# GpSimd makes two of the five weight sums in the last seven branch groups of a Strassen-Winograd decoder block

## Chip, cores and metric

One Trainium2 chip, all 8 cores, the same program on each with its own 1024 tokens (the weights are the same for all). The metric is the device time of the slowest core in microseconds.

## Reference

A decoder block with x of 2 x 4096 tokens by 4096 channels: RMSNorm, a wide input projection, two mixers (a causal multi-scale pool and a gated short convolution, both 2048 wide), per-channel sigmoid gates, an output projection with residual, and a last RMSNorm.

```python
h = rmsnorm(x, norm_w)
u_p, z_p, u_c, b_c, c_c, z_c, g_logit = split(h @ w_in)
y_pool = causal_multiscale_pool(u_p, pool_w, pool_scale) * silu(z_p)
y_conv = causal_gated_shortconv(u_c, b_c, c_c, conv_w, conv_b) * silu(z_c)
br = einsum('bsnc,ncd->bsnd', stack([y_pool, y_conv], 2), w_branch)
gates = sigmoid(g_logit.reshape(b, s, 2, d) + gate_b)
x = x + sum(gates * br, axis=2) @ w_out
return rmsnorm(x, final_norm_w)
```

## The kernel before

**Products.** Each product of activations and weights is cut into 2 x 2 blocks and computed with seven block products in the place of eight (Winograd's form of Strassen). The tokens of a core are two halves of 512 columns, the channels of the output two chunks of 128, and the depth two halves. A *group* `g` is one pair of output chunks: it takes four raw weight blocks (`"11"`, `"12"`, `"21"`, `"22"`), five sums of them, and seven products in the order M3, M1, M5, M7, M4, M6, M2. There are 129 groups in the list `GROUPS`. Groups 81 to 112 are the branch groups, `("br", n)` with n = 0 to 31, so n = 25 to 31 are the groups 106 to 112. Groups 113 to 118 are half products of the output projection (`wl`, `wh`), 119 to 128 whole ones (`wo`). A branch group has half the depth: its blocks have 1024 columns, and each product is 8 matmuls of 128x128 by 512.

**VectorE (DVE)** makes the five sums of a group in bf16: T3 = 12 - 22 and T1 = 11 + 22 (`sums_first`), T4 = 21 - 11 (`sum_t4`), T7 = 21 + 22 (`sum_t7`) and T6 = 11 + 12 (`sum_t6`). The first three go to three shared places, T7 and T6 are written in place over the raw blocks `"21"` and `"12"`. Each shared place is free again when the product of the group before has read it. VectorE also combines the seven products into the four quadrants of the output (`c12`, `c11`, `c21_c22`: six instructions of 512 columns that each read one PSUM bank; the first of the last three writes d1 and is line 918) and does what follows on them.

**VectorE's order** is written by hand. In the iteration of group g: `c21_c22(g-1)`, `first_use(g-1)`, `c12(g)`, `second_use(g-1)`, `sums_first(g+1)`, `c11(g)`, `sum_t4(g+1)`, and for groups without a halo `sum_t7(g+1)`, `sum_t6(g+1)`. For a branch group `first_use` is `br_gate`: four products with the gates. For a group of the second branch (br = 1) four additions of the first branch's held product and five sums of the merged quadrants follow. The order of the branch groups is: n = 0 to 4 the first branch of five chunks, then eleven pairs (first branch, second branch), then n = 27 to 31 the second branch of the same five chunks. So up to n = 26 a heavy and a light `br_gate` take turns, and from n = 27 on all five are heavy.

**TensorE (PE)** runs the products in the order of the groups. Before M3 of group g it waits for T3 of g, before M7 for T7, before M6 for T6. Its matmuls are line 480.

**GpSimd (POOL)** has only DMA issues in its queue. `weights_in(g, which)` waits until the product that last read the place is done (`BEFORE[g]` is g - 4 for the branch groups) and issues the load of one block. The order is `"22"` and `"21"` after M7, `"12"` after M6, `"11"` after M2.

**SyncE (SP)** issues the other transfers of this stretch in one queue: a branch group of the second branch sends its raw sums away (`raw_away`, line 1390), and two places for gates and held products are filled again (`place_back`, lines 1343, 1346 and 1347; 1 MB each). At n = 25 and at n = 31 it also loads the merged tiles for the output projection (lines 1406 and 1426).

`ACC` and `RS` are two f32 tensors of 1024 columns: the squares of the first norm, and its per-token factors, which the last group before the branch groups reads last (`scaled`).

Of the kernel before, what the change touches and what calls it, by code (L numbers as in the profile page):

```python
# [7 lines left out]
BF16 = mybir.dt.bfloat16  # L8
AF = mybir.ActivationFunctionType
ALU = mybir.AluOpType  # L10
# [4 lines left out]
T = 2 * TH  # L15
# [27 lines left out]
M3, M1, M5, M7, M4, M6, M2 = range(7)  # L43
NT = 7
# [14 lines left out]
NA = len(GROUPS)  # L59
# [33 lines left out]
NG = len(GROUPS)  # L93
# [7 lines left out]
PLACE, TURN, BEFORE = [], [], []  # L101
# [15 lines left out]
SCALED_BEFORE = [0]  # L117
# [15 lines left out]
RAW = {"22": 0, "21": 1, "12": 2, "11": 3}  # L133
RAW_ORDER = ("22", "21", "12", "11")
# [5 lines left out]
STAGE_FROM = 4  # L140


def staged_at(g):
    return STAGED[3 * (g - STAGE_FROM) // 2:3 * (g + 1 - STAGE_FROM) // 2] if g >= STAGE_FROM else []


def has_halo(g):
    return GROUPS[g][0] in HALO_KINDS


def build_program():
# [22 lines left out]
    with es:  # L174
# [12 lines left out]
        ACC = sbuf("ACC", T, F32)  # L187
        RS = sbuf("RS", T, F32)
# [11 lines left out]
        def semaphores(names):  # L200
            return [semaphore(n) for n in names.split()]
# [8 lines left out]
            "zp_silu zc_silu y_scaled gate_sig x_squared xh_squared hrs_root rs_root h_copied first_sig first_copied")  # L210
        xn_squared, frs_root = semaphores("xn_squared frs_root")

        t3_made, t1_made, t7_made, t4_made, t6_made = semaphores("t3_made t1_made t7_made t4_made t6_made")
        c12_made, d2_made, c11_made, c21_made, d1_made, c22_made = semaphores(
            "c12_made d2_made c11_made c21_made d1_made c22_made")
        ones_set, inv_min, inv_set, acc_made, hacc_made, mean_made, rs_made = semaphores(
# [10 lines left out]
        w_in = [semaphore(f"w{i}") for i in range(16)]  # L227
# [38 lines left out]
        def raw(g, which, cols):  # L266
            at = (4 * (PLACE[g] // 2) + RAW[which]) * WSLOT + PLACE[g] % 2 * 1024
            return WR[:, at:at + cols]

        def shared(i, cols):  # L270
            return WR[:, (8 + i) * WSLOT:(8 + i) * WSLOT + cols]

        def wcols(g):
            return 1024 if GROUPS[g][0] in HALF_KINDS else 2048

        def weights(g, m):
            n = wcols(g)
            return {M3: shared(0, n), M1: shared(1, n), M4: shared(2, n), M5: raw(g, "22", n), M7: raw(g, "21", n),
                    M6: raw(g, "12", n), M2: raw(g, "11", n)}[m]

# [142 lines left out]
        def tensor_program(t):  # L423
# [94 lines left out]
            for g in range(NG):  # L518
                halo = has_halo(g)
                if halo:  # L520
                    if g == 1:
                        t.wait_ge(hh_made, 1)
                    t.wait_ge(d2_made, g)
                    if HALOS_BEFORE[g]:
                        t.wait_ge(hb_copied, HALOS_BEFORE[g])
                    for which in RAW_ORDER:
                        loaded(g, which)
                elif g >= 1 and has_halo(g - 1):
                    t.wait_ge(hb_copied, HALOS_BEFORE[g])
                t.wait_ge(t3_made, g + 1)  # L530
                bank_free(g, "A")
                product(g, M3, "A", True, ("21", 0, True, pe_h21) if halo else None)
                t.wait_ge(t1_made, g + 1)
                bank_free(g, "C")
                product(g, M1, "C", True, ("11", 0, False, None) if halo else None)
                if g == 0:
                    t.wait_ge(acc_made, 32)
                    for th in range(2):
                        t.wait_ge(first_copied, FIRST_OUT.index(6 + th) + 1)
                        t.matmul(ps[6 + th][:, 0:TH], ones, ACC[:, th * TH:(th + 1) * TH], start=True,  # L540
                                 stop=True).then_inc(pe_sums, 1)
                loaded(g, "22")
                bank_free(g, "B")
                if g >= 1 and has_halo(g - 1):
                    t.wait_ge(hb_copied, HALOS_BEFORE[g])
                product(g, M5, "B", True, ("12", 1, True, pe_h12) if halo else None)
                t.wait_ge(t7_made, g + 1)
                t.wait_ge(s1_copied, g + 1)
                product(g, M7, "C", False, ("22", 1, False, pe_halo) if halo else None)
                t.wait_ge(t4_made, g + 1)  # L550
                bank_free(g, "D")
                product(g, M4, "D", True)
                t.wait_ge(t6_made, g + 1)
                t.wait_ge(s3_copied, g + 1)
                product(g, M6, "A", False)
                loaded(g, "11")
                t.wait_ge(s4_copied, g + 1)
                product(g, M2, "D", True)

                kind, n = GROUPS[g]  # L560
                if kind == "zp":

                    t.wait_ge(pw_in, 16 * (n // 2 + 1))
                    t.wait_ge(pl_fixed, 4 * (n // 2 + 1))
                    for i, name in enumerate("BCDA"):
                        ch, th = i // 2, i % 2
                        t.wait_ge({"A": c22_made, "B": d2_made, "C": c11_made, "D": c21_made}[name], g + 1)
                        col = (n % 2 + 2 * ch) * 512
                        for kc in range(4):
                            ins = t.matmul(bank(g, name)[:, 0:TH], PW[:, col + kc * 128:col + (kc + 1) * 128],  # L570
                                           PL[:, kc * T + th * TH:kc * T + (th + 1) * TH],
                                           start=kc == 0, stop=kc == 3)
                        ins.then_inc(pe_mix, 1)
# [236 lines left out]
        def vector_program(v):  # L810
# [406 lines left out]
            for g in range(NG):  # L1217
                if g:
                    c21_c22(g - 1)
                if has_halo(g):  # L1220
                    sum_t7(g)
                if g:
                    first_use(g - 1)
                if g == 1:
                    sum_t6(g)
                    sums_first(g + 1)
                c12(g)
                if g == 0:
                    factors()
                if has_halo(g) and g > 1 and not wide_pool(g - 1):  # L1230
                    sum_t6(g)
                if g:
                    second_use(g - 1)
                if g + 1 < NG and g != 1 and not (g and wide_pool(g - 1)):
                    sums_first(g + 1)
                c11(g)
                if g + 1 < NG:
                    sum_t4(g + 1)
                    if not has_halo(g + 1):
                        sum_t7(g + 1)  # L1240
                        sum_t6(g + 1)
                if GROUPS[g] == ("br", 0):
                    v.memset(ones2, 1.0).then_inc(ones_set, 1)
# [203 lines left out]
        def gpsimd_program(p):  # L1447
            def weights_in(g, which):
                kind, n = GROUPS[g]
                block_no = {"11": 0, "12": 1, "21": 2, "22": 3}[which]  # L1450
                if kind == "br":
                    src = wbs_d[n][block_no]
                elif kind in ("wl", "wh"):
                    src = wos_d[n][block_no]
                elif kind == "wo":
                    src = wo_d[n][block_no]
                elif kind in ("gl", "gh"):
                    src = ws_d[n - 29][block_no]
                else:
                    src = win_d[WIN_INDEX[kind, n]][block_no]  # L1460
                if kind in ("gl", "wl"):
                    src = src[:, 0:1024]
                elif kind in ("gh", "wh"):
                    src = src[:, 1024:2048]
                if g < 2:
                    p.wait_ge(pe_first, 2 * (4 * g + RAW[which] + 1))
                else:
                    after = {"22": M7, "21": M7, "12": M6, "11": M2}[which]
                    p.wait_ge(pe_prod, NT * BEFORE[g] + after + 1)
                p.dma_start(out=raw(g, which, wcols(g)), in_=src, max_dma_last_dim=8192).then_inc(  # L1470
                    w_in[4 * PLACE[g] + RAW[which]], 16)
# [19 lines left out]
                    weights_in(g, which)  # L1491
            p.wait_ge(pe_sums, 2)
            p.dma_start(out=PW[:, :], in_=pw_d[0], max_dma_last_dim=8192).then_inc(pw_in, 16)
            for g in range(2, NG):
                if GROUPS[g] == ("gl", 29):
                    p.wait_ge(staged, 16 * len(STAGED))
                for which in RAW_ORDER:
                    weights_in(g, which)
                for name, n, part in staged_at(g):
                    stage(name, n, part)  # L1500
                kind, n = GROUPS[g]
                if kind == "up" and n % 2 == 0:
                    p.wait_ge(pe_mix, 4 * n)
                    p.dma_start(out=PW[:, :], in_=pw_d[n // 2], max_dma_last_dim=8192).then_inc(pw_in, 16)
# [146 lines left out]
```

## Time and profile before

| | us |
|---|---|
| median of 3 runs | 2918.26 (2917.87 to 2986.99) |
| the profiled execution's own time | 2901.53 |
| its span, slowest core (core 0) | 2900.0 |
| spans of the 8 cores | 2892.6 to 2900.0 |
| busy in the span: PE, DVE, ACT, POOL | 2794.9, 1897.3, 517.4, 369.2 |
| mean granted TensorE clock by core | 0.990 to 0.992 |

All times inside the kernel are microseconds from the start of the span of core 0. The median is 16.7 above the profiled execution's own time, and the own time 1.5 above the span. PE is busy for 96% of the span; for a change to the sums what counts is the few places where PE is not busy, and which engine or transfer ended those waits.

### The profile page before, as it was taken

How to read it: one execution, taken by the hardware profiler on the slowest of the kernel's cores; microseconds unless marked ns; L12 is line 12 of the kernel's file. 1: busy time of each engine (PE TensorE's matmuls, PEld its weight loads, DVE VectorE, ACT ScalarE, POOL GpSimd, SP SyncE). 2: the span in 40 equal slices, each digit the busy share in tenths (PEclk: the TensorE clock that was granted, in tenths of full speed). 3: DMA queues.
4: the chain of work that ended last, by engine and by line, in shares of the span. 5: the costliest groups of instructions: out<-in, count | busy, mean ns of one | idle time of the engine just before them, and what ended most of it. 6: DMA issues, size and time to landing. Idle time of an engine off the chain costs nothing.

```text
span 2900.0 us, 40127 instructions; the slowest of 8 cores (2892.6 to 2900.0 us)
## 1 busy us (share of the span) xinstructions
PE 2794.9 (96%) x14210; PEld 1305.4 (45%) x14492; DVE 1897.3 (65%) x2555; ACT 517.4 (18%) x752; POOL 369.2 (13%) x685
## 2 busy tenths in 40 slices
PE   6899999999999999999999999999999999999994
PEld 2344444444444444444444444444444444444454
DVE  7765666655685666746654444445889999866637
ACT  7411111111101111011111111111211111222221
POOL 0101111111110111111111111102111111100031
PEclk9999999999999999999999999999999999999997
DMA  9868677777878778586888999855976669787799
GB/s 265 172 106 147 116 132 130 122 143 126 133 119 142 120 130 136 95 150 116 136 155 153 178 150 177 153 131 166 306 237 223 221 219 299 214 197 174 183 307 307
DMA packets 173472, 499.25 MB, mean 172 GB/s; under 512 B 14944, under 2 KB 75744, under 8 KB 160096
## 3 DMA queue, kind: packets, MB, share of 16 engines
q0 software_dynamic: 85904, 307.28, 59.4%
q1 hardware_dynamic: 87376, 189.40, 19.1%
q8 instruction: 122, 2.00, 0.3%
q14 instruction: 70, 0.57, 0.1%
HBM read 638.57 MB, written 147.46 MB: 271 GB/s over the span
## 4 chain that ended last, share of the span: by engine, by line
PE 87%; DVE 5%; DMA 3%; issue 2%; SPq 1%; another core or an unknown queue 0%; ACT 0%; DVEq 0%; POOL 0%; ACTq 0%; POOLq 0%
PE ps L480 84%; PE ps L591 2%; DMA BIG<-x 2%; DVE BIG L812 2%; DVE BIG L818 1%; PE ps L570 1%; PE ps L475 1%; DMA PW<-gate_hold 1%; SPq L1313 1%; DVE WR L812 0%; DMA WR<-win 0%; DVE WR L815 0%; DMA raw_hold<-PW 0%; SPq L1346 0%
## 5 line engine op out<-in xcount | busy, mean ns | idle before, releaser
L480 PE MATMUL ps<-BIG,WR 128*128 128x512 bf16 x11713 | 2617.6, 379 | 27.2 <-DVE WR L815 11.2
L480 PEld LDWEIGHTS ps<-BIG,WR 128*128 128x128 bf16 x11984 | 1168.5, 98 | 1437.4 <-issue 30.5
L812 DVE TENSOR_TENSOR WR<-WR 128x2048 bf16<-128x2048 bf16 (+1 forms) x387 | 392.3, 1036 | 45.6 <-PE ps L475 43.6
L1470 POOL DMA_DIRECT2D WR<-win x300 | 159.2, 533 | 1648.4 <-PE ps L480 1543.4
L812 DVE TENSOR_TENSOR BIG<-ps,SV 128x512 f32<-128x512 f32 x292 | 194.5, 686 | 225.4 <-PE ps L480 203.1
L815 DVE TENSOR_TENSOR WR<-WR 128x2048 bf16<-128x2048 bf16 (+1 forms) x258 | 266.8, 1034 | 1.7 <-DMA WR<-win 1.6
L475 PE MATMUL ps<-hh,WR 128*128 128x16 bf16 x1536 | 261.4, 170 | 6.3 <-DVE SV L910 2.0
L757 ACT ACTIVATE SV<-ps 128x512 f32<-128x512 f32 x129 | 77.0, 597 | 1051.1 <-PE ps L480 998.3
L910 DVE TENSOR_TENSOR SV<-SV,ps 128x512 f32<-128x512 f32 x129 | 88.5, 686 | 266.9 <-ACT SV L785 266.4
L785 ACT ACTIVATE SV<-ps 128x512 f32<-128x512 f32 x129 | 77.0, 597 | 709.4 <-PE ps L480 674.9
L918 DVE TENSOR_TENSOR SV<-SV,ps 128x512 f32<-128x512 f32 x129 | 88.3, 684 | 166.9 <-PE ps L480 160.4
L812 DVE TENSOR_TENSOR SV<-ps,SV 128x512 f32<-128x512 f32 x204 | 135.7, 686 | 67.8 <-PE ps L480 55.9
L818 DVE TENSOR_TENSOR BIG<-BIG,RS 128x1024 f32<-128x1024 f32 x148 | 174.6, 1221 | 5.9 <-DVE BIG L812 0.5
L475 PEld LDWEIGHTS ps<-hh,WR 128*128 128x128 bf16 x1536 | 146.6, 95 | 5.2 <-issue 2.5
L759 ACT ACTIVATE SV<-ps 128x512 f32<-128x512 f32 x129 | 77.0, 597 | 302.8 <-PE ps L480 288.3
L1470 POOL DMA_DIRECT2D WR<-wbr_half x128 | 68.4, 536 | 318.4 <-PE ps L480 288.9
L501 PE MATMUL ps<-BIG,WR 128*128 128x512 bf16 x251 | 59.7, 391 | 23.0 <-ACT BIG L655 22.7
L812 DVE TENSOR_TENSOR BIG<-BIG 128x512 bf16<-128x512 bf16 (+3 forms) x97 | 70.6, 757 | 15.6 <-ACT BIG L655 10.0
L591 PE MATMUL ps<-BIG,WR 128*128 128x256 bf16 (+1 forms) x524 | 77.0, 308 | 0.2
L818 DVE TENSOR_TENSOR BIG<-BIG,SV 128x512 f32<-128x512 f32 (+1 forms) x109 | 75.7, 756 | 1.7
L996 DVE SCALAR_TENSOR_TENSOR STG<-ps,prm_sb,BIG 128x512 bf16<-128x512 f32 x32 | 21.8, 744 | 75.0 <-ACT BIG L712 63.6
L591 PEld LDWEIGHTS ps<-BIG,WR 128*128 128x128 bf16 x528 | 51.7, 98 | 25.6 <-issue 0.6
(120 smaller groups left out, 1000.1 us busy)
## 6 DMA issues: line engine op xcount, KB each, us to landing
WR<-win POOLq DMA_DIRECT2D x300, 512.0 KB, 7.4
wbr_half<-wbr POOLq DMA_DIRECT2D x64, 512.0 KB, 11.2
WR<-wbr_half POOLq DMA_DIRECT2D x128, 256.0 KB, 6.0
gate_hold<-BIG SPq DMA_DIRECT2D x27, 1024.0 KB, 5.4
BIG<-x SPq DMA_DIRECT2D x26, 1024.0 KB, 19.2
WR<-wo POOLq DMA_DIRECT2D x40, 512.0 KB, 9.7
BIG<-gate_hold SPq DMA_DIRECT2D x17, 1024.0 KB, 11.4
ys_hold<-STG SPq DMA_DIRECT2D x16, 896.0 KB, 14.3
```

What stands on the lines that cost most here:

```text
L475: h = t.matmul(halo_bank(g)[:, ch * HALO:(ch + 1) * HALO], raw(g, which, 2048)[:, k * 128:(k + 1) * 128], hh[:, hk * HALO:(hk + 1) * HALO] ...
L480: ins = t.matmul(bank(g, name)[:, 0:TH], w[:, k * 128:(k + 1) * 128], operand(g, m, k), start=fresh and k == 0, stop=k == K - 1, skip_grou ...
L591: ins = t.matmul(dir_bank(f, r, ch)[:, 0:hi - lo], w[:, k * 128:(k + 1) * 128], tile(k, at)[:, lo % TH:lo % TH + hi - lo], start=half == 0 ...
L757: a.activation(out=S3[i], in_=bank(g, "A")[:, 0:TH], func=AF.Copy).then_inc(s3_copied, 1)
L759: a.activation(out=S1[i], in_=bank(g, "C")[:, 0:TH], func=AF.Copy).then_inc(s1_copied, 1)
L785: a.activation(out=S4[i], in_=bank(g, "D")[:, 0:TH], func=AF.Copy).then_inc(s4_copied, 1)
L812: return v.tensor_tensor(out=out, in0=in0, in1=in1, op=ALU.add)
L815: return v.tensor_tensor(out=out, in0=in0, in1=in1, op=ALU.subtract)
L818: return v.tensor_tensor(out=out, in0=in0, in1=in1, op=ALU.mult)
L910: v.tensor_tensor(out=D2, in0=S4[g % 2], in1=bank(g, "B")[:, 0:TH], op=ALU.subtract).then_inc(d2_made, 1)
L918: v.tensor_tensor(out=S1[g % 2], in0=S1[g % 2], in1=bank(g, "D")[:, 0:TH], op=ALU.subtract).then_inc(d1_made, 1)
L1470: p.dma_start(out=raw(g, which, wcols(g)), in_=src, max_dma_last_dim=8192).then_inc(w_in[4 * PLACE[g] + RAW[which]], 16)
```

## The change

For the groups 106 to 112 GpSimd adds T7 and T6, out of place, into the halves of `ACC` and `RS` (even groups and odd groups). VectorE leaves these fourteen instructions out. PE waits for a new semaphore `gpsimd_summed` ahead of M7 and M6 of these groups. In GpSimd's queue the pair of sums of group g - 3 stands ahead of the loads of group g. Where the place was last used by one of the seven groups, the load of `"21"` waits for M4 and no longer for M7.

```diff
+GPSIMD_SUMS = [NA + _n for _n in range(25, 32)]
...
+        GT7 = [ACC[:, 0:T // 2].bitcast(BF16), RS[:, 0:T // 2].bitcast(BF16)]
+        GT6 = [ACC[:, T // 2:T].bitcast(BF16), RS[:, T // 2:T].bitcast(BF16)]
+
         def weights(g, m):
             n = wcols(g)
+            if g in GPSIMD_SUMS and m in (M7, M6):
+                return (GT7 if m == M7 else GT6)[g % 2]
...
-                t.wait_ge(t7_made, g + 1)
+                if g in GPSIMD_SUMS:
+                    t.wait_ge(gpsimd_summed, 2 * GPSIMD_SUMS.index(g) + 1)
+                else:
+                    t.wait_ge(t7_made, VECTOR_SUMS_BEFORE[g] + 1)
...
-                    if not has_halo(g + 1):
+                    if g + 1 not in GPSIMD_SUMS and not has_halo(g + 1):
                         sum_t7(g + 1)
                         sum_t6(g + 1)
...
-                    after = {"22": M7, "21": M7, "12": M6, "11": M2}[which]
+                    after = {"22": M7, "21": M4 if BEFORE[g] in GPSIMD_SUMS else M7, "12": M6, "11": M2}[which]
...
+            def gpsimd_sums(g):
+                i = GPSIMD_SUMS.index(g)
+                if i == 0:
+                    p.wait_ge(scaled, 2 * SCALED_BEFORE[NA])
+                if i >= 2:
+                    p.wait_ge(pe_prod, NT * (g - 2) + M6 + 1)
+                for which in RAW_ORDER:
+                    p.wait_ge(w_in[4 * PLACE[g] + RAW[which]], 16 * TURN[g])
+                p.tensor_tensor(out=GT7[g % 2], in0=raw(g, "21", 1024), in1=raw(g, "22", 1024),
+                                op=ALU.add).then_inc(gpsimd_summed, 1)
+                p.tensor_tensor(out=GT6[g % 2], in0=raw(g, "11", 1024), in1=raw(g, "12", 1024),
+                                op=ALU.add).then_inc(gpsimd_summed, 1)
+
             for g in range(2, NG):
+                if g - 3 in GPSIMD_SUMS:
+                    gpsimd_sums(g - 3)
```

## Rows read from the trace of the kernel before

**Rows 1.** The page: engines' busy time, and VectorE's busy tenths in 40 slices.

```profile
PE 2794.9 (96%) x14210; PEld 1305.4 (45%) x14492; DVE 1897.3 (65%) x2555; ACT 517.4 (18%) x752; POOL 369.2 (13%) x685
...
DVE  7765666655685666746654444445889999866637
```

**Rows 2.** TensorE's waits from 1900 to 2900: total us, times, longest.

```profile
PE ps L480 <- DVE WR L815: 7.9, 5, 2.4
```

**Rows 3.** Timeline of TensorE: start, us, what, [idle before <-releaser].

```profile
2369.67 46.14 PE L480 MATMUL ps<-BIG,WR 128*128 128x512 bf16 x209
2416.92 12.25 PE L480 MATMUL ps<-BIG,WR 128*128 128x512 bf16 x55 [1.11 <-DVE WR L815]
2431.58 2.72 PE L480 MATMUL ps<-BIG,WR 128*128 128x512 bf16 x7 [2.41 <-DVE WR L815]
...
2446.51 12.25 PE L480 MATMUL ps<-BIG,WR 128*128 128x512 bf16 x54 [1.00 <-DVE WR L815]
2460.55 12.25 PE L480 MATMUL ps<-BIG,WR 128*128 128x512 bf16 x55 [1.80 <-DVE WR L815]
2474.37 25.84 PE L480 MATMUL ps<-BIG,WR 128*128 128x512 bf16 x117 [1.58 <-DVE WR L815]
```

**Rows 4.** Timeline of VectorE: two sums, three combining instructions, later ones.

```profile
2356.56 1.29 DVE L812 TENSOR_TENSOR WR<-WR 128x1024 bf16<-128x1024 bf16 x2
2357.77 0.68 DVE L918 TENSOR_TENSOR SV<-SV,ps 128x512 f32<-128x512 f32 x1
2358.36 1.28 DVE L812 TENSOR_TENSOR SV<-ps,SV 128x512 f32<-128x512 f32 x2
2359.75 1.90 DVE L818 TENSOR_TENSOR WR<-WR,SV 128x512 f32<-128x512 f32 x3
...
2380.14 0.68 DVE L815 TENSOR_TENSOR WR<-WR 128x1024 bf16<-128x1024 bf16 x1
...
2392.18 0.68 DVE L918 TENSOR_TENSOR SV<-SV,ps 128x512 f32<-128x512 f32 x1
...
2473.34 0.68 DVE L815 TENSOR_TENSOR WR<-WR 128x1024 bf16<-128x1024 bf16 x1
```

**Rows 5.** VectorE's waits from 2356 to 2474: total us, times, longest.

```profile
DVE WR L818 <- DMA PW<-gate_hold: 1.1, 1, 1.1
DVE BIG L812 <- DMA PL<-gate_hold: 0.9, 1, 0.9
DVE SV L910 <- ACT SV L785: 0.8, 2, 0.4
DVE STG L812 <- DMA mg_hold<-STG: 0.5, 1, 0.5
DVE SV L812 <- PE ps L480: 0.2, 1, 0.2
DVE SV L812 <- remote: 0.2, 1, 0.2
...
DVE BIG L812 <- DMA raw_hold<-PW: 0.2, 1, 0.2
```

**Rows 6.** Timeline of GpSimd: `"11"` of group 109, then the loads of group 110.

```profile
2368.00 0.54 POOL L1470 DMA_DIRECT2D WR<-wbr_half  x1 [1.19 <-PE ps L480]
2374.90 1.06 POOL L1470 DMA_DIRECT2D WR<-wbr_half  x2 [6.37 <-PE ps L480]
2378.36 0.54 POOL L1470 DMA_DIRECT2D WR<-wbr_half  x1 [2.39 <-PE ps L480]
2380.08 0.54 POOL L1470 DMA_DIRECT2D WR<-wbr_half  x1 [1.19 <-PE ps L480]
```

**Rows 7.** The chain of work that ended last: start, us, what.

```profile
2413.99 8.43 SPq L1346
2422.47 15.28 DMA PW<-gate_hold
...
2451.92 7.37 SPq L1426
2459.38 9.02 DMA raw_hold<-PW
```

**Rows 8.** Stretches: stretch, us, busy of each engine (count), clock, DMA share, GB/s.

```profile
2368.00:2392.00 24.00, 23.89 (x111) 10.88 (x112) 22.64 (x40) 3.58 (x6) 4.27 (x8) 1.00 0.68 201
...
2416.00:2474.40 58.40, 50.27 (x220) 22.08 (x226) 54.73 (x98) 7.17 (x12) 9.09 (x17) 0.97 0.99 312
```

**Rows 9.** Groups by line and shape, 1900 to 2400: count, busy us, mean ns.

```profile
L728 ACT ACTIVATE BIG<-BIG,prm_sb 128x1024 f32<-128x1024 f32 x14 | 15.4, 1141 | 4.6 <-DVE BIG L818 4.6
```

More of the change, by code:

```diff
@@ L140 @@
 STAGE_FROM = 4
+GPSIMD_SUMS = [NA + _n for _n in range(25, 32)]
+VECTOR_SUMS_BEFORE = [0]
+for _g in range(NG):
+    VECTOR_SUMS_BEFORE.append(VECTOR_SUMS_BEFORE[-1] + (_g not in GPSIMD_SUMS))
 def staged_at(g):
@@ L211, in build_program @@
         xn_squared, frs_root = semaphores("xn_squared frs_root")
-        t3_made, t1_made, t7_made, t4_made, t6_made = semaphores("t3_made t1_made t7_made t4_made t6_made")
+        t3_made, t1_made, t7_made, t4_made, t6_made, gpsimd_summed = semaphores(
+            "t3_made t1_made t7_made t4_made t6_made gpsimd_summed")
         c12_made, d2_made, c11_made, c21_made, d1_made, c22_made = semaphores(
@@ L552, in tensor_program @@
                 product(g, M4, "D", True)
-                t.wait_ge(t6_made, g + 1)
+                if g in GPSIMD_SUMS:
+                    t.wait_ge(gpsimd_summed, 2 * GPSIMD_SUMS.index(g) + 2)
+                else:
+                    t.wait_ge(t6_made, VECTOR_SUMS_BEFORE[g] + 1)
                 t.wait_ge(s3_copied, g + 1)
```

## The prediction

> **What bounds the kernel now.** I read the page first, for the engines' shares: PE is busy for 96% of the span, so a change of the sums can only win what PE loses by waiting for them, or lose what it makes PE wait more [rows 1]. The tenths of VectorE stand at 8 and 9 in the branch groups, where the change sits, so there VectorE is close behind PE [rows 1]. Next come TensorE's waits over the last thousand microseconds: the only ones that matter here are five, of 7.9 us together, all for a sum of line 815, which is T3 of the next group [rows 2]. The timeline of PE puts them: PE runs through until 2415.81 and then has a hole ahead of each of the groups 110, 111, 112, 113 and 114 [rows 3]. A branch group is 56 matmuls; 55 to 56 of them take 12.25, and the pitch of PE without a hole is 12.1: GpSimd's load of `"11"`, which follows M2, comes at 2368.00 and again at 2380.08 [rows 6].
>
> The holes are there because from n = 27 on every group is heavy for VectorE. Its instructions stand back to back at a pitch of 0.60 (an instruction shown with 0.68 overlaps the next), and one heavy iteration is some 13.9 against PE's 12.1. From d1 of group 107 at 2392.18 to the end of T3 of group 114 at 2474.02 are 81.8 us; in them VectorE waits for transfers for 0.5 + 0.9 + 1.1 + 0.2, unrounded 2.6 [rows 4, 5]. The third view is the chain that ended last. It does not only run through VectorE here: one of its steps is 8.43 in SyncE's queue and 15.28 of a gate load, another 7.37 in that queue and 9.02 of the raw sums' store [rows 7]. The DMA share is 0.68 until 2392 and 0.99 from 2416 to 2474 [rows 8]. So in the very stretch where VectorE is late the transfers are full too. That is the point on which the size of any gain hangs.
>
> All that can be won is thus the five holes and what the pauses cost in clock (the granted clock is 0.97 in that stretch against 1.00 before), about 9 us of 2900, or 0.3%.
>
> **The change part by part, made against the profiled execution (own time 2901.53, span 2900.0; the median of the runs is 16.7 higher, and I add the difference that I work out to the median).**
>
> *Removed: fourteen sums on VectorE.* T7 and T6 of one group are 1.21 from the first start to the next instruction (2356.56 to 2357.77) [rows 4], so 7 x 1.21 = 8.4. They stand in the iterations of the groups 105 to 111. In those of 105 and 107, whose neighbours are light, VectorE has waits of its own (for PE and for ScalarE's copy, 0.8 and some 0.5 in the two, 1.3 together) [rows 5], and d1 then comes right at PE's M2. So of a saving alone only the part behind 2392.18 counts: groups 109 to 112, 4 x 1.21 = 4.8.
>
> *Added: fourteen sums on GpSimd.* No row shows GpSimd adding anything. Below: VectorE does the same sum in 0.60 to 0.68 [rows 4]. Above: an engine that must take the two inputs one after the other. ScalarE takes one stream of 1024 columns in 1.14 [rows 9], two streams would be 2.3. I take 2.3, as GpSimd is not known from these rows to be as fast as VectorE, so 4.6 for a pair. Where do they lie? The pair of group g - 3 stands behind the load of `"11"` of group g - 1, that is behind M2 of group g - 5. For the pair of group 108 this is 2380.08 + 0.54, and the next issue comes only after 6.4 us of waiting [rows 6]. So 4.6 fit into GpSimd's own gap, and no load is issued later. The pair is needed at M7 of its group, which is one whole group and three products on: 12.1 + 5.2 - 0.6 = 16.7 us after it starts. Its inputs were issued two groups before it starts. So GpSimd's own time costs nothing at 2.3; the cover is gone when a sum takes 5 us (2 x 5 + 4 issues of 0.54 is a PE group of 12.1).
>
> *What the GpSimd sums do to VectorE.* This is the disputed term. Both engines read the weight blocks in SBUF, both with two inputs per instruction. The nearest rows: a DMA issue of GpSimd at 2380.08 stands beside a VectorE sum at 2380.14 that takes its usual 0.68 [rows 4, 6]. But an issue reads no tensor, so it tells only that VectorE is not held by GpSimd being busy. The ends: VectorE is not held at all (0), or for the whole pair (4.6). I take a value between: VectorE's instructions with two SBUF inputs (the weight sums, the gate products, the merged sums) cannot run beside a GpSimd sum, those that read a PSUM bank can. Beside a pair lie d1, c21 and c22, which take 2357.77 to 2359.75 = 1.98 [rows 4]. Held: 4.6 - 1.98 = 2.6, say 2.7 with the handing over. No row stands nearer to one end; this value is in the middle of them (2.3) and has a mechanism, so it is my forecast.
>
> A rule bears on this. The Trainium skill, "SBUF — State Buffer", section "SBUF: two separate sides", says that GpSimd shares a port pair with VectorE as an exclusive lock for the whole instruction, and that a VectorE instruction with two SBUF inputs is shut out by a GpSimd instruction that reads SBUF. No row of the kernel before can show it. "GPSIMD Engine Reference", section "Performance versus the Vector engine", gives 4497 ns for a two-input add of 2048 f32 columns, so an estimate of 2.25 for 1024. By these two the held time would be 4.5 - 1.98 = 2.5 per pair and the sum below +5 instead of +6.6. The rule speaks against the change: by it more is held than is taken away.
>
> *The load of `"21"` behind M4* comes one product (1.7) later for groups 110 to 116. It is needed by T4 some two groups on; nothing. The same holds for the semaphore waits on PE: they name things long done.
>
> *Sum.* From d1 of group 104 (2357.77, on time with PE) to the end of T3 of group 114 (2474.02) are 116.25. Waits that vanish when VectorE is late: 1.3 + 2.6 = 3.9. Work left: 112.3 - 8.4 + 7 x 2.7 = 122.8. That is **6.6 later** than 116.25. T3 of 114 is what releases PE in both kernels, and behind it PE runs on without a hole [rows 3], so the 6.6 stay to the end. From the start of group 107 at 2380.1, PE without holes would start 114 at 2464.8 (7 x 12.1); it starts at 2474.4, so holes and slow clock are 9.6 now and would be 16, from group 107 on. What is late next: VectorE's own sums, with the transfers no longer waited for.
>
> Prediction: span 2906.6, own time 2908, median 2918.3 + 6.6 = **2925**.
>
> **The rivals.**
>
> (a) *VectorE is not held, and the transfers are what binds.* For it: the DMA share of 0.99, and the waits already there for the gate loads and the raw sums' store [rows 5, 8]. The gate load into PW that VectorE awaits until 2437.75 stood 8.43 in SyncE's queue and 15.28 on its way [rows 7], so what VectorE saves ahead of it is spent as a longer wait. The store of raw sums that landed at 2468.4 [rows 7] holds the merged sums ahead of T3 of 114. Then the 4.8 turn into DMA waits and the difference is 0, time 2918.
>
> (b) *Faster: VectorE is not held, and the transfers follow.* The stores and gate loads are triggered by VectorE's own instructions, so they may move ahead with it. Then 81.8 - 4.8 - 2.6 = 74.4, the end of T3 of 114 comes 7.4 earlier (2466.6, behind the 2464.8 of a PE without holes, so VectorE still decides), time 2911. It decides if a GpSimd sum costs VectorE less than 0.6 each. Against it: full transfers.
>
> (c) *VectorE is held for the whole pair*, for example because the two fall where VectorE has only two-input work: 112.3 - 8.4 + 7 x 4.6 = 136.1, so +19.9, time 2938.
>
> (d) *Slower by over 2%: GpSimd is too slow.* From 5 us a sum on, its queue is longer than a PE group; at 9 us a sum each group takes 2 x 9 + 2.2 = 20.2 against 12.1, 7 x 8.1 = 57 us, time 2975. This needs a sum thirteen times as long as VectorE's; no row speaks for it.
>
> That the change does not do what it says: fourteen sums of GpSimd must appear; the code leaves no way for them to be skipped.
>
> **How the numbers follow.** Forecast (held beside two-input work) 0.55 at 2925; (a) 0.24 at 2918; (b) 0.12 at 2911; (c) 0.07 at 2938; (d) 0.02. The held time is not known to better than its ends, so the range goes from (b) to just past (c): 2911 to 2939. A difference of 2% is 58 us, about what a measurement of this kernel can tell from no change; all but (d) lie far within it. Faster by over 2%: 0.01; within 2%: 0.96; slower: 0.03.
>
> **What would show it.** In the profile of the changed kernel: fourteen GpSimd adds of 128x1024, start to start about 2.3 or more; VectorE instructions of two SBUF inputs with durations of 2 to 3 instead of 0.68 beside them, or gaps ahead of them, about 2.7 for each pair; PE's holes for line 815 starting at group 107 and adding up, with the clock, to 16 before group 114; VectorE's waits for gate loads gone; start of PE's group 114 near 2481. If VectorE's durations stay at 0.68 the held term is wrong, and then the start of 114 tells (a) from (b): 2474 or 2467. If PE waits ahead of M7, it is (d). The forecast would also be wrong if GpSimd's sums fell into VectorE's waits, as the light groups have them.

## The result and the profile after

The changed kernel is slower, by less than 2%: the ratio of its runs to those of the kernel before is 1.0056, with a 95% interval of 1.003 to 1.0081, so 16 us (9 to 24) of 2918. Medians over 21 runs each were 2938.14 and 2917.87; the intervals leave out runs in which one half of the chip was disturbed, which both kernels had. The profiled execution has a span of 2912.3 on core 2 (before 2900.0 on core 0), an own time of 2913.88 (before 2901.53), and spans from 2900.1 to 2912.3 over the cores. The forecast was 6.6 slower: the sign and the mechanism hold, the size was short by more than half.

The first view is again the engines' busy time on the page, for the slowest core. VectorE has fourteen instructions fewer [rows 1] and yet is busy for 15 us more, so what its other instructions last longer is 15 + 8.4, some 24 us:

```profile
PE 2813.3 (97%) x14492; PEld 1305.8 (45%) x14492; DVE 1912.6 (66%) x2541; ACT 517.5 (18%) x752; POOL 399.9 (14%) x699
```

TensorE's waits from 1900 to 2900 (total, times, longest) answer to [rows 2]. 7.9 have become 20.7, again for sums of VectorE and for none of GpSimd's:

```profile
PE ps L492 <- DVE WR L833: 20.1, 7, 7.8
...
PE ps L492 <- DVE WR L830: 0.6, 1, 0.6
```

Its timeline answers to [rows 3]: start, us, what, [idle before <-releaser]. The products M7 and M6 of a changed group now read ACC or RS. There are two long holes, ahead of the groups 107 and 110, and several of the old length. Group 114 starts at 2486.22. Group 105 started at M2 of 104, whose load follows at 2352.72 here and 2355.91 before; from there to the start of 114 are 133.5 against 118.5:

```profile
2364.81 5.34 PE L492 MATMUL ps<-BIG,WR 128*128 128x512 bf16 x24 [0.54 <-DVE WR L833]
2369.99 1.89 PE L492 MATMUL ps<-BIG,ACC 128*128 128x512 bf16 x8
...
2384.86 6.79 PE L492 MATMUL ps<-BIG,WR 128*128 128x512 bf16 x24 [7.80 <-DVE WR L833]
...
2412.32 1.89 PE L492 MATMUL ps<-BIG,WR 128*128 128x512 bf16 x8 [1.68 <-DVE WR L833]
...
2431.56 7.32 PE L492 MATMUL ps<-BIG,WR 128*128 128x512 bf16 x24 [6.20 <-DVE WR L833]
...
2459.55 5.34 PE L492 MATMUL ps<-BIG,WR 128*128 128x512 bf16 x24 [1.68 <-DVE WR L833]
...
2486.22 13.97 PE L492 MATMUL ps<-BIG,WR 128*128 128x512 bf16 x64 [1.59 <-DVE WR L833]
```

GpSimd's timeline shows two of the seven pairs, in the gap that [rows 6] has. An add takes 2.1 (the next starts 2.07 later), the pair 4.2:

```profile
2378.15 2.12 POOL L1520 TENSOR_TENSOR ACC<-WR 128x1024 bf16<-128x1024 bf16 x1
2380.22 2.12 POOL L1522 TENSOR_TENSOR ACC<-WR 128x1024 bf16<-128x1024 bf16 x1
...
2426.45 2.12 POOL L1520 TENSOR_TENSOR RS<-WR 128x1024 bf16<-128x1024 bf16 x1
2428.52 2.12 POOL L1522 TENSOR_TENSOR RS<-WR 128x1024 bf16<-128x1024 bf16 x1
```

And VectorE's timeline beside them. For each pair one row (for the fifth two) carries the *hold*: the instruction stands still beside a GpSimd add, and this shows as a duration that is too long and not as idle time. The kernel before has 1.29, 0.68 and 1.90 for the same instructions [rows 4], and for the two forms that are not there:

```profile
2394.16 2.50 DVE L818 TENSOR_TENSOR PL<-PL,SV 128x512 f32<-128x512 f32 x4
...
2400.41 0.75 DVE L815 TENSOR_TENSOR STG<-PW,STG 128x512 bf16<-128x512 bf16 x2
```

In the changed kernel they are:

```profile
2353.38 5.15 DVE L830 TENSOR_TENSOR WR<-WR 128x1024 bf16<-128x1024 bf16 x2
...
2366.37 3.76 DVE L833 TENSOR_TENSOR WR<-WR 128x1024 bf16<-128x1024 bf16 x1
...
2377.98 4.98 DVE L833 TENSOR_TENSOR STG<-PW,STG 128x512 bf16<-128x512 bf16 x2
...
2400.72 5.49 DVE L836 TENSOR_TENSOR PL<-PL,SV 128x512 f32<-128x512 f32 x4
...
2411.87 2.61 DVE L830 TENSOR_TENSOR WR<-WR 128x1024 bf16<-128x1024 bf16 x1
2414.41 0.67 DVE L928 TENSOR_TENSOR SV<-SV,ps 128x512 f32<-128x512 f32 x1
2415.18 0.69 DVE L830 TENSOR_TENSOR SV<-ps,SV 128x512 f32<-128x512 f32 x1
2415.79 1.23 DVE L833 TENSOR_TENSOR WR<-WR 128x1024 bf16<-128x1024 bf16 x1
...
2426.41 4.79 DVE L833 TENSOR_TENSOR WR<-WR 128x1024 bf16<-128x1024 bf16 x1
...
2448.36 4.49 DVE L836 TENSOR_TENSOR WR<-WR,SV 128x512 f32<-128x512 f32 x3
```

The holds are 3.9, 3.1, 4.2, 3.0, 2.5, 4.1 and 2.6 (the last against 1.90 for three), 23.3 together. Every held instruction has two inputs in SBUF; the two at 2414.41 and 2415.18, with a PSUM bank as one input, lie beside a GpSimd add and take their usual 0.67 and 0.69. The 4.79 at 2426.41 is T3 of group 110, for which PE waits: here VectorE was not let in between the two adds either. That is not always so. In the first and the fifth pair, whose first add starts 0.10 and 0.14 ahead of VectorE's row, VectorE's sum runs between the adds, and the second add then carries a hold of its own, 2.57 in the place of 2.12:

```profile
2411.73 2.21 POOL L1520 TENSOR_TENSOR ACC<-WR 128x1024 bf16<-128x1024 bf16 x1
2413.90 2.57 POOL L1522 TENSOR_TENSOR ACC<-WR 128x1024 bf16<-128x1024 bf16 x1
```

VectorE's waits answer to [rows 5]. Those for transfers are gone, and those for ScalarE and PE, 0.8 and 0.2 before, are longer:

```profile
DVE SV L928 <- ACT SV L803: 2.3, 1, 2.3
DVE SV L936 <- PE ps L492: 0.8, 1, 0.8
```

The stretch that answers to the second of [rows 8] (stretch, us, busy of each engine, clock, DMA share, GB/s) has a DMA share of 0.84 where it was 0.99: VectorE waits for none of them any more, and they have room.

```profile
2413.00:2486.20 73.20, 62.53 (x278) 27.18 (x277) 70.90 (x113) 8.96 (x15) 22.65 (x26) 0.95 0.84 254
```

On three of the cores (0, 1 and 4) PE's waits are 15.2, on five 20.7; their spans are 2900 to 2905 and 2908 to 2912. The last experiment deals with that.

### The profile page after: what moved, and what is told of

Read it like the earlier page. It is cut to its first block, busy times and chain, and to the rows that moved or that the text cites. A ratio compares the mean times of both kernels' runs of the same rounds, so it can differ in the third digit from the quotient of the medians.

```text
span 2912.3 us, 40443 instructions; the slowest of 8 cores (2900.1 to 2912.3 us)
## 1 busy us (share of the span) xinstructions
PE 2813.3 (97%) x14492; PEld 1305.8 (45%) x14492; DVE 1912.6 (66%) x2541; ACT 517.5 (18%) x752; POOL 399.9 (14%) x699
## 4 chain that ended last, share of the span: by engine, by line
PE 85%; DVE 7%; DMA 3%; issue 3%; SPq 1%; another core or an unknown queue 0%; DVEq 0%; POOL 0%; ACT 0%; ACTq 0%; POOLq 0%
PE ps L492 83%; DVE BIG L830 2%; DMA BIG<-x 2%; PE ps L609 1%; DMA BIG<-raw_hold 1%; DVE BIG L836 1%; DVE WR L833 1%; PE ps L588 1%; DVE WR L830 1%; SPq L1331 1%; PE ps L487 0%; DVE SV L830 0%; DMA WR<-win 0%; DVE STG L830 0%
```

## Experiments

The measure in all of them, beside the ratio, is the sum of PE's waits for weight sums in each core's trace, *the holes*: 7.5 to 8.5 before, 15.2 or 20.7 after. They are given for the cores with a mean granted clock of 0.987 or more, where they repeat well; a ratio is uncertain by 3 us at best. *The path* is the time from M2 of group 104 to PE's start of group 114, in the cores named: 116.4 to 119.1 before, in the changed kernel 125.9 to 127.1 on the cores 0, 1 and 4 and 133.4 to 135.7 on the others. *Held* is how much longer VectorE is busy within the path than with the same instructions and no GpSimd work: 111.5 with all its sums (before), 103.2 without the fourteen (sums left out). In the changed kernel it is busy for 126.4 on core 2, so held for 23.2 or 3.3 a pair, and for 118.9 on core 0, held for 15.7. *The core time* is the median span of the cores with a clock of 0.987 or more over all runs, less the same for the kernel before in the same series; it is certain to 1 or 2 us where nothing else is said.

**Extra adds.** The kernel before, and pairs of GpSimd adds at the seven places, their result read by nobody (`extra_done` counts them, and the next loads wait for it).

```diff
+                p.tensor_tensor(out=ACC[:, 0:512].bitcast(BF16), in0=raw(g, "22", 1024), in1=raw(g, "11", 1024), op=ALU.add).then_inc(extra_done, 1)
+                p.tensor_tensor(out=ACC[:, 512:1024].bitcast(BF16), in0=raw(g, "22", 1024), in1=raw(g, "11", 1024), op=ALU.add).then_inc(extra_done, 1)
```

> The kernel before, with VectorE's fourteen sums kept, and a pair of GpSimd adds of 128x1024 bf16 put into GpSimd's queue at the seven places of the change; their result goes to ACC and is read by nobody. Theory (a GpSimd add holds VectorE's instructions with two SBUF inputs): nothing is saved and each pair costs VectorE 3.3 as in the profile of the changed kernel, 7 x 3.3 = 23, less up to 4 of waits that it swallows: 19 to 25 us slower than before, holes of PE up by as much. Rival (GpSimd's adds cost nothing and the loss of the change comes from its other edits: the places in ACC and RS, the new waits of PE, the later load of 21): within 2 us of before, VectorE's durations at 0.68.

Measured: ratio 1.0092 (1.0052 to 1.0132), holes 24.3 to 25.6, so 17 more than before, path 141 (core 0), held 23.2. The ratio is 27 us (15 to 38), the core time 21.5, within the 19 to 25 expected. GpSimd's adds alone make the loss, and more than the whole loss of the change; none of its other edits is needed for it.

**Extra copies**, one input in the place of two.

```diff
+                p.tensor_copy(out=ACC[:, 0:512].bitcast(BF16), in_=raw(g, "22", 1024)).then_inc(extra_done, 1)
+                p.tensor_copy(out=ACC[:, 512:1024].bitcast(BF16), in_=raw(g, "22", 1024)).then_inc(extra_done, 1)
```

> As the extra adds, but each GpSimd add is a copy of 128x1024 bf16, one SBUF input. Theory (any GpSimd instruction that reads SBUF holds VectorE's two-input instructions for as long as it lasts): the cost is in proportion to the copies' time; at 1.1 to 2.1 a copy 2.2 to 4.2 a pair, so 8 to 25 slower than before. Rival (only a GpSimd instruction with two inputs collides): within 2 us of before, VectorE's durations at 0.68.

Measured: a copy takes 1.05, a pair 2.1; holes 11.0, path 121.7 (core 0), ratio 1.0004 (0.9969 to 1.0039), which tells nothing at this size; core time 3.5 longer. VectorE's sums beside the first pair (core 2) last 2.96 in the place of 1.29, beside the next two pairs the excess is 0.9 and 0.4. So one input is enough to hold. The 8 expected as the least was missed: the time is 3.5 longer and the path 3 to 5. The hold is 6.2, or 0.9 a pair, and the waits that VectorE had anyway (2.6 for transfers and 0.8 for ScalarE on core 0) swallow part of it.

**Extra memsets**, which read nothing.

```diff
+                p.memset(ACC[:, 0:512].bitcast(BF16), 0.0).then_inc(extra_done, 1)
+                p.memset(ACC[:, 512:1024].bitcast(BF16), 0.0).then_inc(extra_done, 1)
```

> As the extra adds, but each GpSimd add is a memset of 128x1024 bf16: it writes SBUF and reads nothing. Theory (the shared thing is the reading side): VectorE's durations beside it stay at 0.68, PE's holes 7.5 to 8, time within 2 us of before. Rival (any access of GpSimd to SBUF holds VectorE): held for as long as the memsets last, holes up in proportion, like the copies' 11.0.

Measured: ratio 0.9999 (0.9987 to 1.0011), holes 6.9 to 8.5, core time 1.3 shorter, nothing held (busy 111.4 on core 1). VectorE's timeline beside GpSimd's shows sums at their usual length. On core 1 two memsets lie from 2351.10 to 2352.96:

```profile
2351.10 0.97 POOL L1500 MEMSET ACC<- 128x1024 bf16 x1
2351.99 0.97 POOL L1501 MEMSET ACC<- 128x1024 bf16 x1
```
```profile
2351.22 1.28 DVE L812 TENSOR_TENSOR WR<-WR 128x1024 bf16<-128x1024 bf16 x2
```

It is GpSimd's reading of SBUF that holds VectorE.

**Extra adds of half the columns.** The same seven pairs with 512 columns an add.

```diff
+                p.tensor_tensor(out=ACC[:, 0:256].bitcast(BF16), in0=raw(g, "22", 512), in1=raw(g, "11", 512), op=ALU.add).then_inc(extra_done, 1)
+                p.tensor_tensor(out=ACC[:, 512:768].bitcast(BF16), in0=raw(g, "22", 512), in1=raw(g, "11", 512), op=ALU.add).then_inc(extra_done, 1)
```

> As the extra adds, with 512 columns an add in place of 1024. Theory (VectorE is held for as long as GpSimd reads): a pair lasts about 2.2 instead of 4.2 and holds VectorE's two-input instructions for 1.0 to 1.7 less what lies in VectorE's own PSUM work; PE's holes 10 to 13 us, like the pair of copies, which lasts as long (11.0). Rival (a fixed price per GpSimd instruction): holes about 24 as with the full adds.

Measured: an add takes 1.1, holes 10.0 to 11.7, ratio 1.0021 (0.9997 to 1.0044), core time 4.1 longer. The price goes with the time for which GpSimd reads and not with the number of instructions: 4.2 a pair give holes of 24 to 26, 2.2 give 10 to 12, as the copies do. It is not in proportion to that time. Held are 3.3 of 4.2, 1.0 of 2.2 and 0.9 of the copies' 2.1 (7.2 and 6.2 over the seven): in each case some 1.0 to 1.2 of a pair lies beside work that is not held, and the rest is paid.

**Sums left out.** The changed kernel with both adds of GpSimd dropped, which leaves out part of the branch products.

```diff
-                return (GT7 if m == M7 else GT6)[g % 2]
+                return raw(g, "22" if m == M7 else "11", n)
...
-                p.tensor_tensor(out=GT7[g % 2], in0=raw(g, "21", 1024), in1=raw(g, "22", 1024),
-                                op=ALU.add).then_inc(gpsimd_summed, 1)
```

> The changed kernel with T7 and T6 of the groups 106 to 112 made by nobody: the products M7 and M6 of these groups read the raw blocks 22 and 11 in their place, so part of the branch product is left out. GpSimd keeps its waits and the later load of 21. Theory (GpSimd's adds hold VectorE): without them the change is 0 to 7.4 us faster than before; if the transfers bind, near 0, with longer waits of VectorE for gate loads and for the raw sums' store. Rival (other edits cost): still some 12 to 16 slower than before.

Measured: ratio 1.0016 (0.9983 to 1.0049), holes 6.3 to 10.2, path 117.2 to 120.2 (the six cores that count), core time 1.0 shorter. With VectorE 8.4 lighter and nothing in exchange, there is next to no gain. VectorE's waits (core 0) say why; for transfers they are 6.8 in the place of 2.6:

```profile
DVE WR L832 <- DMA PW<-gate_hold: 3.6, 1, 3.6
...
DVE BIG L826 <- DMA PL<-gate_hold: 1.9, 1, 1.9
...
DVE BIG L832 <- DMA BIG<-gate_hold: 1.3, 1, 1.3
```

**Light transfers, with and without the sums.** The loads of gates and held products for n = 27 to 31 cut to a quarter or a half, which leaves out part of the gating.

```diff
+                if n >= 27:
+                    if use % 4 < 3:
+                        s.dma_start(out=PLACES[use % 4][:, 0:TH], in_=g4[:, 0]).then_inc(gate_in[use % 4], 16)
+                        return
```

> The kernel with the fourteen sums left out, and besides the gate and held-product loads of the branch groups 27 to 31 cut to a quarter or a half of their bytes (the rest of those gates is stale, so part of the gating is left out). Theory (without GpSimd's adds the gain is eaten by full transfers): VectorE has 4.8 less work and none of its 2.6 of waits for transfers, so the end of T3 of group 114 comes 7.4 earlier; PE's holes 0.5 to 3 us against 7.5 to 7.9 before. Rival (the gain goes elsewhere, not to the transfers): holes 6 to 10 as with the sums left out alone.

> The kernel before with only the cut of the gate and held-product loads (same part of the gating left out), VectorE makes all its sums. Theory: only the 2.6 of VectorE's waits for transfers go, its work stays: PE's holes 4.5 to 6 us. Rival (the transfers alone make the holes): holes 0 to 2.

Measured: holes 2.7 without the sums (cores 6 and 7; the others were at lower clocks), 7.5 to 7.9 with them. The path is 112.9 (cores 6 and 7) and 116.4 (cores 0 and 1). With the sums the ratio is 0.9981 (0.9954 to 1.0007) and the core time the same as before; without them there is no ratio, and the core time is 5.7 shorter, known only to within 0.4 to 7.8. So two bounds lie one on the other: VectorE's own work gives 116.4, the transfers 117 to 120. The kernel before shows the first too: its cores 1 and 4, where VectorE waits for no gate load, have a path of 116.4. Taking away one bound gives at most the 2 to 3 between the cores, both give 3.5 to 6. The light transfers alone missed what I expected (holes of 4.5 to 6): on core 0 they fell by 0.6 and the path by 2.1, of which 1.5 is PE's busy time (109.9 and 108.4), that is slow clock behind the holes.

**The pair behind T4.** The changed kernel with each pair later in GpSimd's queue and behind a wait for VectorE's T4, so that other work of VectorE runs beside it.

```diff
+                p.wait_ge(t4_made, g + 1)
...
                 for which in RAW_ORDER:
+                    if which == "11" and g - 3 in GPSIMD_SUMS:
+                        gpsimd_sums(g - 3)
                     weights_in(g, which)
```

> The changed kernel with each pair of GpSimd adds one step later in GpSimd's queue, between the loads of 12 and 11, and behind a wait for VectorE's T4 of the same group, so that d1, c21 and c22 (1.98 us, one PSUM input each) run beside the pair's 4.2. Theory (what counts is what VectorE runs beside the pair): held 4.2 - 2.0 = 2.2 a pair in place of 3.3, 7 x 2.2 = 15.4 against 8.4 saved, so 3 to 9 slower than before and some 8 faster than the changed kernel. Rival (the place does not matter, each pair costs its 3.3 or its full time): 12 to 20 slower than before.

Measured: ratio 1.0018 (0.9988 to 1.0048), core time 6.2 longer (3 to 9 expected), holes 11.8 to 12.1, path 124.4 (core 1). VectorE is held for 15.9, or 2.3 a pair (2.2 expected). The same adds at another moment cost 3.3 to 8.8 less in the holes, and about 10 less in core time.

**T7 alone, where the change has it, and T7 behind T6.** GpSimd makes one sum in the place of two; in the second kernel it waits for VectorE's T6, the last thing ahead of d1, c21 and c22.

> GpSimd makes only T7 of the seven groups, at the place in its queue that the change has (behind the load of 11 of the group before last), with no wait for VectorE. Theory (the hold depends on what VectorE runs at that moment): held 0.5 to 2.1 an add, 1.3 in the mean, against 0.6 saved: 7 x 0.7 = 5, less the 2 of VectorE's waits for transfers and with more if an add falls on the T3 that PE waits for: PE's holes 9 to 14 us, more than with the same adds behind T6 (4.7 to 7.3). Rival (place does not matter): the same 5 to 7.

> GpSimd makes only T7 of the groups 106 to 112, between its loads of 12 and 11 and behind a wait for VectorE's T6 of the same group; VectorE makes T6 as before. One add of 2.1 then lies beside d1, c21 and c22 (1.98, one PSUM input each). Theory (only two-input work is held): held 0.1 to 0.4 an add against 0.6 saved, and the saving meets the transfers as in the kernel with the sums left out: PE's holes for line-833 sums 6 to 9 us (7.5 to 7.9 before, 15.2 to 20.7 in the changed kernel), time within 3 us of before. Rival (each add costs VectorE its whole 2.1 wherever it lies): 7 x (2.1 - 0.6) = 10 slower than before, holes 15 or more.

Measured: T7 alone 1.0000 (0.9988 to 1.0012), holes 6.7 to 9.8, on five of the eight cores under the 9 to 14 that I expected: some adds fell beside PSUM work by themselves (on core 4 the second, the fourth and the seventh). T7 behind T6: 1.0001 (0.9985 to 1.0018), holes 6.5 to 7.3, of which 1.1 to 1.4 are now for GpSimd's sum, path 117.3. The core times are 0.2 and 0.5 shorter, which is no difference; so place shows in the holes (up to 9.8 against at most 7.3) and not in the time. On core 0, VectorE's timeline beside the add at 2385.76 shows the three combining instructions unheld and the gate products held by 0.2 (2.73 against 2.50); beside four others of the seven it is 0.5:

```profile
2385.76 2.12 POOL L1517 TENSOR_TENSOR ACC<-WR 128x1024 bf16<-128x1024 bf16 x1 [1.07 <-DVE WR L827]
```
```profile
2385.51 0.69 DVE L933 TENSOR_TENSOR SV<-SV,ps 128x512 f32<-128x512 f32 x1 [0.15 <-PE ps L492]
2386.12 1.28 DVE L827 TENSOR_TENSOR SV<-ps,SV 128x512 f32<-128x512 f32 x2
2387.50 2.73 DVE L833 TENSOR_TENSOR PL<-PL,SV 128x512 f32<-128x512 f32 x4
```

A place in which the offload costs nothing exists; but by the two bounds there is nothing to win, and no version here beats the kernel before.

**The changed kernel again, and with light transfers.**

> The changed kernel once more, for the two lengths that its cores showed in the first profile (holes of 15.2 on three cores, 20.7 on five). Theory (the hold depends on where a pair starts against VectorE's own order, which PE's lateness moves): again each core at one of these two, 15 or 20 to 21, perhaps others in other numbers, never one in between by a smooth spread. Rival (a matter of the chip or of the transfers): holes spread evenly between 10 and 25.

> The changed kernel with the gate and held-product loads of the branch groups 27 to 31 cut (part of the gating left out). Theory (in the changed kernel VectorE is late by its holds and waits for no transfer): the holes stay at 15 or 20 to 21. Rival (part of the change's loss is contention of the transfers): holes 3 or more below those.

Measured: ratio 1.0091 (1.0072 to 1.0111), holes 20.6 to 20.7 on the six cores that count; with light transfers the same on all eight. The core times are 16.0 and 15.6 longer. Transfers have no part in the loss. Of the 22 cores of these profiles and of the first one, three are at 15.2 and 19 at 20.6 to 20.8, none between, as expected.

The two lengths part at the fifth pair. On all 22 cores VectorE's T1 of group 109 starts 0.14 or 0.15 behind GpSimd's first add. On 19 of them the add goes first and T1 is held, 2.61 long, as on core 2 (2411.73 and 2411.87, shown above). On three T1 goes first, with its usual 0.68, and the add is held, 2.81 long. So it is on core 0, in GpSimd's and VectorE's timelines:

```profile
2414.28 2.81 POOL L1520 TENSOR_TENSOR ACC<-WR 128x1024 bf16<-128x1024 bf16 x1
```
```profile
2414.43 0.68 DVE L830 TENSOR_TENSOR WR<-WR 128x1024 bf16<-128x1024 bf16 x1
```

With T1 done 1.9 earlier, PE has no hole of 0.6 for it, and VectorE is ahead of the sixth pair. That pair starts at 2428.20 on core 0, when T3 of group 110 (2427.03) is done, and meets D2, c11, d1, c21 and c22: it holds only T4, for 0.6.

```profile
2427.03 0.68 DVE L833 TENSOR_TENSOR WR<-WR 128x1024 bf16<-128x1024 bf16 x1
...
2429.63 1.27 DVE L833 TENSOR_TENSOR WR<-WR 128x1024 bf16<-128x1024 bf16 x1
```

On core 2 it starts at 2426.45 and holds that T3 for 4.1. So a choice between two instructions that meet makes 7.5 to 8.5 us of path on a core.

PE's clock behind the 7.8 hole does not make it. The 24 products there take 7.91, 7.00 and 6.70 on the three short cores and 6.6 to 8.2 on the 19 long ones. A slower PE makes the path longer, and by about its own lateness: in the first profile 127.1 against 125.9 on the short cores with 7.91 and 6.70, 135.4 to 135.7 against 133.4 and 133.5 on the long ones with 8.0 to 8.2 and 6.7 to 6.8.

## Why the prediction came out as it did

*GpSimd's price and cover.* Taken as 2.3 an add; it is 2.1, so a pair is 0.4 shorter than forecast. The pair fits into the gap and PE never waits for `gpsimd_summed`, as forecast.

*The disputed term.* That instructions of VectorE with two inputs in SBUF are held when GpSimd reads SBUF, and those with a PSUM input are not, is what the rows and the memset, copy and half-size runs show. The rule of the Trainium skill, "SBUF — State Buffer", section "SBUF: two separate sides" (an exclusive lock against two-input VectorE instructions when GpSimd reads SBUF), agrees with these, the memsets included. My size, 2.7 a pair, was short: it is 3.33 (23.3 over 7). The failed step is "Beside a pair lie d1, c21 and c22": it gave 1.98 of cover, and the rows show 4.2 - 3.3 = 0.9. The pair starts behind PE's M2 (0.6 behind it), and VectorE is late by then, so it meets sums, merged sums and gate products. That is 7 x 0.63 = 4.4 us. Two errors partly cancel in it: with a pair of 4.2, the same 1.98 of cover would have left 2.2 held, so the cover alone was wrong by 1.1 a pair, some 8 us, and the add taken too long hid about 3 of them by luck.

*Waits that vanish when VectorE is late.* Taken as 3.9, all gone. The transfers' part, 2.6, did go. But behind the first long hole PE restarts late and at a lower clock (0.78 over the 6.8 us from 2384.80), and then VectorE waits for ScalarE and for PE: 2.3 + 0.8 + two of 0.25. That is another 3.5. With both, 6.6 + 4.4 + 3.5 = 14.5, against 15.0 measured (133.5 on core 2, the slowest after, and 118.5 on core 0, the slowest before). On the cores 0, 1 and 4 the path grew by 8.6 to 9.9 only; the fifth pair made the difference there.

*Sum, holes and place.* Forecast start of 114 near 2481 and 16 of loss ahead of it; measured 2486.2 on core 2 and 2481.3 on core 0. That core 0 hits 2481 is luck: it began group 105 1.7 earlier than in the trace before, and its path is 127.1 where 125.1 was forecast. The first hole is a group earlier than forecast, 0.54 ahead of 106.

*The rivals.* (a) and (b) need VectorE unheld and fall; but what (a) says of the transfers was shown by the sums left out: the lighter VectorE alone is no gain. (b), transfers that follow, is refuted by the same run. (c), 4.6 a pair, is nearly what single pairs reach (4.2 and 4.1), not the mean; by the number alone its +19.9 is nearer to the measured 16 than my +6.6. (d) needed 5 us an add and GpSimd takes 2.1.

*What stays open.* What decides which of two instructions goes first when they start 0.14 apart was not tried, nor why VectorE is let in between the two adds of some pairs and not of others. Why the same 24 products behind the same hole took 6.6 on one core and 8.2 on another was not tried either. The ratio of the second series, 1.0091, is too high for the change: in all four of its runs the slowest core is one of two with a clock of 0.98 (2925.4 to 2927.3), the slowest core at 0.987 or more is at 2912.4 to 2915.7, and no run of the kernel before that the ratio uses has such a core. The core time of 16.0 is without it and agrees with the first ratio, 1.0056 or 16 us.

## What to carry to other kernels

Before work goes from VectorE to GpSimd, count VectorE's instructions with two SBUF inputs in the stretch: beside a GpSimd instruction that reads SBUF they stood still here. So an add that costs VectorE 0.6 and GpSimd 2.1 loses unless VectorE has about 2 us of work with a PSUM input to put beside it, and then GpSimd's wait must be tied to VectorE's order and not to PE's. Ask also by leaving the work out altogether what the offload could bring at best: here nothing, because full transfers stood right behind VectorE. And look at the durations of VectorE, as a hold is not shown as a wait.

## What the hardware showed that was not expected

VectorE can be shut out over two GpSimd adds that follow each other: one sum lasted 4.79 across both. It can also get in between, and then GpSimd's second add is held in turn, 2.57 in the place of 2.12. When a GpSimd add and a VectorE sum start 0.14 apart, either may go first, and this one choice made a core's path 7.5 to 8.5 us shorter on 3 cores of 22. Of a pair of GpSimd instructions some 1.0 to 1.2 us was free and the rest was paid, for pairs of 2.1, 2.2 and 4.2. A GpSimd copy of 128x1024 bf16 took 1.05, an add 2.1, a memset 0.97.
